# Shift and scale from unsplit float32 ada blocks as the stationary operand

**Profiler page.** How to read it: one execution, slowest core, us unless ns; L and a number is a source line. 1 busy time by engine, 2 the same in 40 slices (tenths; PEclk the granted TensorE clock), 3 DMA queues, 4 the chain that set the end, 5 groups by cost and what they waited for, 6 DMA issues and landing times.

```text
span 350.3 us, 3862 instructions; the slowest of 8 cores (342.7 to 350.3 us)
## 1 busy us (share of the span) xinstructions
PE 309.1 (88%) x1396; PEld 242.4 (69%) x1396; DVE 275.8 (79%) x393; ACT 196.5 (56%) x254; POOL 18.5 (5%) x32
## 2 busy tenths in 40 slices
PE   0189987997299999889999999999999999999995
PEld 0156765775188889867777886568788888887754
DVE  0678999979999835757667789885899977977882
ACT  3676644267306046156656586741978858767840
POOL 2000000000000000089100000000000000000000
PEclk9999999899778888868888888887689999999998
DMA  7999968699900698699999958819599999999911
GB/s 182 313 346 335 333 191 237 203 255 324 327 5 1 186 293 302 179 322 334 326 346 312 344 179 233 299 33 298 218 281 311 347 314 357 322 319 352 339 60 60
DMA packets 26230, 90.35 MB, mean 258 GB/s; under 512 B 3042, under 2 KB 4194, under 8 KB 26212
## 3 DMA queue, kind: packets, MB, share of 16 engines
q1 hardware_dynamic: 26212, 90.11, 80.4%
HBM read 89.58 MB, written 0.52 MB: 257 GB/s over the span
## 4 chain that ended last, share of the span: by engine, by line
PE 56%; DVE 25%; DMA 11%; ACT 3%; SPq 2%; issue 2%; DVEq 0%; ACTq 0%
PE ps L475 14%; PE ps L476 13%; PE ps L477 13%; DVE w_lo L991 9%; DMA raw<-in_units 8%; DVE acc L1011 4%; DMA ada_t<-in_ada_t 3%; PE ps L657 3%; PE ps L642 2%; DVE w_lo L1045 2%; DVE ada_lo L1045 2%; PE ps L650 2%; DVE xT L1058 1%; PE ps L739 1%; SPq L387 1%
## 5 line engine op out<-in xcount | busy, mean ns | idle before, releaser
L991 DVE TENSOR_TENSOR w_lo<-raw,w_hi 128x1024 fp32r<-128x1024 f32 x112 | 132.0, 1226 | 13.2 <-ACT w_hi L806 13.2
L806 ACT ACTIVATE w_hi<-raw 128x1024 fp32r<-128x1024 f32 x112 | 116.3, 1062 | 45.1 <-DMA raw<-in_units 44.4
L475 PE MATMUL ps<-w_hi,hi_h 128*128 128x512 f32 x88 | 38.2, 434 | 12.3 <-DVE w_lo L991 12.3
L1011 DVE SCALAR_TENSOR_TENSOR acc<-ada_r,c_silu,acc 128x1024 f32<-128x1024 f32 x30 | 38.4, 1279 | 3.8 <-DMA ada_r<-in_ada_r 2.9
L476 PE MATMUL ps<-w_hi,lo_h 128*128 128x512 f32 x88 | 37.2, 422 | 0.0
L477 PE MATMUL ps<-w_lo,hi_h 128*128 128x512 f32 x88 | 36.8, 418 | 0.0
L475 PEld LDWEIGHTS ps<-w_hi,hi_h 128*128 128x128 f32 x88 | 18.2, 207 | 18.3 <-DVE w_lo L991 13.8
L475 PE MATMUL ps<-w_hi,aT_hi 128*128 128x512 f32 x64 | 25.8, 403 | 1.7 <-DVE aT_lo L1301 1.0
L475 PE MATMUL ps<-w_hi,h_hi 128*128 128x512 f32 x64 | 26.9, 420 | 0.0
L477 PE MATMUL ps<-w_lo,h_hi 128*128 128x512 f32 x64 | 26.1, 408 | 0.0
L476 PE MATMUL ps<-w_hi,h_lo 128*128 128x512 f32 x64 | 26.1, 408 | 0.0
(11 more groups left out here) (188 smaller groups left out, 561.5 us busy)
## 6 DMA issues: line engine op xcount, KB each, us to landing
raw<-in_units SPq DMA_DIRECT2D x112, 512.0 KB, 9.5
ada_r<-in_ada_r SPq DMA_DIRECT2D x32, 512.0 KB, 10.2
ada_t<-in_ada_t SPq DMA_DIRECT2D x8, 512.0 KB, 11.3
raw<-in_ada_t SPq DMA_DIRECT2D x8, 512.0 KB, 11.7
xT<-in_xT SPq DMA_DIRECT2D x8, 320.0 KB, 8.0
bias<-in_bias SPq DMA_DIRECT2D x8, 192.0 KB, 7.9
pack<-in_pack SPq DMA_DIRECT2D x1, 771.0 KB, 13.9
xn<-in_x SPq DMA_DIRECT2D x1, 512.0 KB, 9.7
```

The lines of the kernel that those rows point to most:

```text
L475: mm(o, xh, wh, start=first, stop=False)
L806: fn(w_hi[s][:], raw[s][:], ACT.Copy).then_inc(hi_done, 1)
L991: TT(w_lo[s][:], raw[s][:], w_hi[s][:].bitcast(F32), ALU.subtract).then_inc(lo_done, 1)
L1011: ins = STT(out=acc[:, m, :], in0=src, scalar=c_silu[:, k, 0:1], in1=acc[:, m, :], op0=ALU.mult, op1=ALU.add)
```

**Old kernel.**

| | before |
|---|---|
| median of 3 runs | 352.93 us (352.57 to 353.55) |
| the profiled execution | 352.03 us, span 350.3 us on its slowest core |
| TensorE busy | 309.1 us, 88% |
| TensorE weight loads | 242.4 us, 69% |
| VectorE busy | 275.8 us, 79% |
| ScalarE busy | 196.5 us, 56% |
| VectorE, low part of one ada block (L1045) | 1.2 us |
| ScalarE, high part of one ada block (L822) | 1.05 us |
| VectorE, copy of one row (L1039) | 0.41 us |
| mean granted TensorE clock, dies 0 and 1 | 0.918 and 0.889 |

**Task.**

```python
silu_c, silu_cc = silu(c), silu(c_ctx)
mod   = silu_c  @ ada_w + ada_b          # (1, 6 * 1024): sh1, s1, g1, sh2, s2, g2
mod_c = silu_cc @ ada_w + ada_b          # the same for the context tokens
h  = rmsnorm(x,   norm1_g) * (1 + s1)  + sh1
hc = rmsnorm(ctx, norm1_g) * (1 + cs1) + csh1
z  = h @ w_in                            # pool input, q, k, v, two gates
kc_, vc_ = split(hc @ w_in[:, KV])
# then: attention and pooling, gates, output projection, squared-ReLU MLP
```

**Change tried.** The 16 ada blocks are no longer split. Each is laid out anew, so that it holds eight 128x128 pieces, and each piece is the stationary operand of one plain float32 matmul whose moving operand is the two silu columns of that feature tile. Eight of them accumulate the shift or the scale of one tile k as columns, in place: the row copy, the turning matmuls and the split of silu fall away. Six blocks are worked off ahead of the K product, two each with k = 1 to 5. The loads are ordered anew: the tokens still come ahead of the first ada block, and the Q units no longer wait for the last ada block. The splits of Q and V units move forward in the program order of VectorE and ScalarE, 8 instead of 11 ada_r blocks are summed during the K product, and ScalarE's square root table is called up early by a dummy Sqrt.

```diff
+T_BEFORE_DIAG = 2
+T_BEFORE_K = 6
+T_WITH_K = (0, 2, 2, 2, 2, 2, 0, 0)
+MODULATED = {1: 3, 2: 4, 3: 5, 4: 6, 5: 7}
-R_WITH_K = (0, 0, 1, 1, 1, 2, 2, 4)
-R_SUMMED = ((0, 1), (0, 2), (0, 3), (4, 5), (6, 7), (0, 7), (0, 7), (0, 7))
-R_FIRST = sum(R_WITH_K)
+R_SUMMED = (0, 0, 1, 2, 4, 5, 6, 7)
+R_FIRST = 11
...
@@ sync engine: order of the loads
+        load_t(T_BEFORE_K - 2)
+        load_unit(U_K)
+        load_t(4)
         sp.wait_ge(acc_zero, 2)
...
-        sp.wait_ge(ada_t_used, ADA_T)
-        for u in range(U_Q, U_V + 2):
+        for u in range(U_Q, U_V):
+            load_r(1)
             load_unit(u)
...
@@ TensorE
-        def ada1(k, halves=range(2)):
-            if k >= 2:
-                pe.wait_ge(mod1_done, k - 1)
-            for half in halves:
-                n = 2 * k + half
-                pe.wait_ge(t_lo_done, n + 1)
-                for e in range(4):
-                    w = slice(e * 2 * P, (e + 1) * 2 * P)
-                    o, c = bank[5 + k % 2][0:4, 0:2 * P], c_parts[:, 4 * half + e, :]
-                    mm(o, c, ada_hi[n % ADA_RING][:, w], start=(4 * half + e == 0), stop=False)
-                    last = mm(o, c, ada_lo[n % T_RING][:, w], start=False, stop=(4 * half + e == KD - 1))
+        def ada1(units):
+            for n in units:
+                k, m = n // 2, n % 2
+                if k >= 3 and m == 0:
+                    pe.wait_ge(mod1_done, k - 2)
+                pe.wait_ge(d_t[n % T_RING], 16 * (n // T_RING + 1))
+                for e in range(KD):
+                    last = mm(bank[ADA_BANKS[k % 3]][:, 2 * m:2 * m + 2], ada_t[n % T_RING][:, e * P:(e + 1) * P],
+                              c_silu[:, e, :], start=(e == 0), stop=(e == KD - 1))
                 last.then_inc(ada_t_used, 1)
-        def turn_ada1(k):
...
-        ada1(0, (0,))
+        ada1(range(T_BEFORE_DIAG))
...
-        ada1(0, (1,))
-        turn_ada1(0)
-        ada1(1)
+        ada1(range(T_BEFORE_DIAG, T_BEFORE_K))
         def before_k(k):
-            if k + 1 < KD:
-                turn_ada1(k + 1)
-            if k + 2 < KD:
-                ada1(k + 2)
+            n = T_BEFORE_K + sum(T_WITH_K[:k])
+            ada1(range(n, n + T_WITH_K[k]))
...
@@ ScalarE
+        fn(rt[:, 50:51], c_sig[:, 0, 0:1], ACT.Sqrt)
-        def t_high(k):
...
@@ VectorE
-        def copy_row(k):
-        def t_low(k):
...
+            if k >= 2:
+                split_to(U_K + k // 2 + 1)
...
+            elif k >= KD - 2:
+                split_to(U_Q + k - (KD - 2) + 1)
+            if k in MODULATED:
+                modulate(MODULATED[k])
+            sum_to(R_SUMMED[k])
+        split_to(U_Q + 3)
+        sum_to(8)
         split_to(U_V)
...
+        split_to(U_V + 1)
         dve.wait_ge(zsum_done, NT)
...
@@ layout of the ada blocks
-    tiles = ada[:, :, 0:2].reshape(2, 4, P, 2, KD, P).transpose(4, 0, 2, 1, 3, 5).reshape(-1, P, 1024)
+    tiles = ada[:, :, 0:2].transpose(3, 2, 1, 0, 4).reshape(-1, P, 1024)
```

More of the change, by code:

```diff
@@ L85 @@
 AX = mybir.AxisListType
-PACK = (("ident", P), ("ones", P), ("norm_g", 2 * KD), ("ada_b", 48), ("sel", 2),
+PACK = (("ident", P), ("ones", P), ("norm_g", 2 * KD), ("ada_b", 48),
         ("cos", BLOCKS * HD), ("sin", BLOCKS * HD), ("k_g", HD), ("q_g", HD),
@@ L91 @@
 PACKED = sum(n for _, n in PACK)
-PACK_FIRST = sum(n for _, n in PACK[:5])
+PACK_FIRST = sum(n for _, n in PACK[:4])
 def places():
@@ L167, in build_in @@
     norm_g = part["norm_g"].rearrange("p (m k) -> p m k", k=KD)
-    sel = part["sel"]
     ada_b, pscale, halo = part["ada_b"], part["pscale"], part["halo"]
@@ L177, in build_in @@
     c_silu = const("c_silu", [P, KD, 2])
-    c_parts = at("c_parts", [P, KD, 4], F32R, off)
-    off += 4 * 4 * KD
     mod1 = const("mod1", [P, 16, 2])
@@ L218, in build_in @@
     q_slots = slice(slot(U_Q), slot(U_Q) + ADA_RING)
-    ada_t = [at(f"ada_t{s}", [P, 1024], F32, F + 20 * KB + 4 * KB * s) for s in range(ADA_RING)] + raw[q_slots]
-    ada_lo = [at(f"ada_lo{s}", [P, 1024], F32R, F + 20 * KB + 4 * KB * s) for s in range(ADA_RING)] + w_lo[q_slots]
-    ada_hi = w_hi[q_slots]
+    ada_t = raw[q_slots] + [at(f"ada_t{s}", [P, 1024], F32, F + 20 * KB + 4 * KB * s) for s in range(ADA_RING)]
     xsq = at("xsq", [P, 2, T], F32, F)
@@ L237, in build_in @@
     sin_k = at("sin_k", [P, BLOCKS, HD], F32, F + 37 * KB)
-    mod_row = at("mod_row", [4, 2, 2, P], F32, F + 18 * KB)
     acc = at("acc", [P, 4, 1024], F32, F + 38 * KB)
@@ L296, in build_in @@
     ada_r_used = sem("ada_r_used")
-    t_hi_done = sem("t_hi_done")
-    t_lo_done = sem("t_lo_done")
-    c_hi_done, c_lo_done = sem("c_hi_done"), sem("c_lo_done")
     sig_done, silu_done = sem("sig_done"), sem("silu_done")
@@ L303, in build_in @@
     ms_ready, root_done, diag_ready, rb_ps = sem("ms_ready"), sem("root_done"), sem("diag_ready"), sem("rb_ps")
-    rb_copied, row_copied, mod1_ps = sem("rb_copied"), sem("row_copied"), sem("mod1_ps")
+    rb_copied = sem("rb_copied")
     mod1_done, gain_ready = sem("mod1_done"), sem("gain_ready")
@@ L339, in build_in @@
     MOD2_BANK = 2
+    SSQ_BANK = 2
+    ADA_BANKS = (5, 6, 7)
     SPANS = ((slice(0, LAT), 0), (slice(LAT, T), 1))
@@ L381, in load_unit @@
                 sp.wait_ge(ada_r_used, ADA_R)
+            elif U_Q <= u < U_V:
+                sp.wait_ge(ada_t_used, T_RING + u - U_Q + 1)
             sp.dma_start(raw[s][:], a["units"][u]).then_inc(d_w[s], 16)
@@ L387, in _ @@
             sp.dma_start(xT[:, n, :], a["xT"][n]).then_inc(d_x[n], 16)
+        load_t(T_BEFORE_K - 2)
+        load_unit(U_K)
+        load_t(4)
         sp.wait_ge(acc_zero, 2)
         sp.dma_start(acc[0:1, GATE1:GATE2 + 1:GATE2 - GATE1, :], a["ada_row"]).then_inc(d_row, 16)
+        load_r(1)
         load_t(2)
[L391 to L395, removed]
-        sp.wait_ge(ada_t_used, ADA_T)
-        for u in range(U_Q, U_V + 2):
+        load_unit(U_K + 1)
+        load_t(2)
+        for _ in range(3):
+            load_t(1)
+            load_r(1)
+        load_t(1)
+        load_unit(U_K + 2)
+        load_r(2)
+        load_unit(U_K + 3)
+        for u in range(U_Q, U_V):
+            load_r(1)
+            load_unit(u)
+        load_unit(U_V)
+        load_r(1)
+        for u in range(U_V + 1, U_P):
             load_unit(u)
@@ L400, in _ @@
         load_r(2)
-        for u in range(U_V + 2, U_GP):
+        for u in range(U_P, U_GP):
             load_unit(u)
@@ L515, in wide @@
             ins.then_inc(w_used, 1)
-        def ada1(k, halves=range(2)):
-            if k >= 2:
-                pe.wait_ge(mod1_done, k - 1)
-            for half in halves:
-                n = 2 * k + half
-                pe.wait_ge(t_lo_done, n + 1)
-                for e in range(4):
-                    w = slice(e * 2 * P, (e + 1) * 2 * P)
-                    o, c = bank[5 + k % 2][0:4, 0:2 * P], c_parts[:, 4 * half + e, :]
-                    mm(o, c, ada_hi[n % ADA_RING][:, w], start=(4 * half + e == 0), stop=False)
-                    last = mm(o, c, ada_lo[n % T_RING][:, w], start=False, stop=(4 * half + e == KD - 1))
-                last.then_inc(ada_t_used, 1)
-        def turn_ada1(k):
[L533 to L537, removed]
+        def ada1(units):
[7 more added lines that the diff above has]
+                              c_silu[:, e, :], start=(e == 0), stop=(e == KD - 1))
+                last.then_inc(ada_t_used, 1)
+        pe.wait_ge(silu_done, 1)
         pe.wait_ge(d_pack, 16)
@@ L542, in _ @@
         for t in range(NT):
-            last = mm(bank[7][:, t:t + 1], xsum[:, t * P:(t + 1) * P], ones[:, 0:1], start=True, stop=True)
+            last = mm(bank[SSQ_BANK][:, t:t + 1], xsum[:, t * P:(t + 1) * P], ones[:, 0:1], start=True, stop=True)
         last.then_inc(ssq_ps, 1)
-        pe.wait_ge(c_lo_done, 1)
-        ada1(0, (0,))
+        ada1(range(T_BEFORE_DIAG))
         for t in range(NT):
@@ L810, in _ @@
         fn(c_sig[:], c_col[:], ACT.Sigmoid).then_inc(sig_done, 1)
+        act.wait_ge(sig_done, 1)
+        fn(rt[:, 50:51], c_sig[:, 0, 0:1], ACT.Sqrt)
         for k in range(KD):
@@ L815, in _ @@
             fn(xsq[:, k % 2, :] if k else xsum[:, :], xT[:, k, :], ACT.Square).then_inc(sq_done, 1)
-        def t_high(k):
[L818 to L824, removed]
         act.wait_ge(ms_ready, 1)
         fn(rt[:, 0:NT], ms[:, 0:NT], ACT.Sqrt).then_inc(root_done, 1)
-        t_high(1)
         act.wait_ge(rb_ps, 1)
         fn(rms_inv[:, :], flat[:, 0:T], ACT.Copy).then_inc(rb_copied, 1)
-        t_high(2)
         for k in range(KD):
+            if k >= 2:
+                split_to(U_K + k // 2 + 1)
             act.wait_ge(xr_done, k + 1)
@@ L836, in _ @@
                    scale=gain1[:, k, c:c + 1]).then_inc(h_full, 1)
[L837 to L841, removed]
+            if k == 0:
+                split_to(U_K + 1)
+            elif k == KD - 2:
+                split_to(U_Q + 1)
+        split_to(U_V)
         act.wait_ge(w_used, U_K + 4)
@@ L849, in _ @@
```

(44 more changed lines are left out.)

**After the run.** Change in run time: +3.3%.

| | before | after |
|---|---|---|
| median | 352.72 us (6 runs, 350.77 to 353.55) | 366.75 us (6 runs, 363.22 to 371.09) |
| ratio | | 1.0334 (95% interval 1.0258 to 1.041) |
| profiled execution | 352.03 us, span 350.3 us | 364.76 us, span 362.9 us |
| VectorE busy | 275.8 us | 254.9 us |
| ScalarE busy | 196.5 us | 180.2 us |

In part of the executions of any of these kernels one die runs at a lower granted clock and the time is longer, so a ratio compares only executions without that (after the change 364.76 and 363.74 us), and where an experiment has too few of them no ratio is given and the stretch ahead of V decides.

What follows compares the result with a forecast made beforehand. The prediction took TensorE's work up to the start of V as the bound: K from 43 to about 91, Q 5.6, V near 96.7, 1.1 us later, less the slow restart, a -0.6 us shift and a little more: 351.8 us, between 346 and 361.

Steps and rivals of the forecast that it cites:

- The start of V moves the end about one for one: From 95.6 us on: TensorE almost never idle, waits some 12 us, so V's start decides the end; predicted 1.1 us later.
- the slow restart at V: After the pause ahead of V: the first eleven matmuls took 4.3 us where 2.6 would do; expected to fall away.
- the pauses ahead of Q and V close: TensorE's idle 2.1 us before Q and 6.7 us before V vanish, as VectorE and ScalarE finish the splits in time.
- 48 matmuls ahead of K at the low pace: Preparation ahead of K: 48 ada matmuls at 0.45 us each, probably slow, so K begins at 43 us against 33.9.
- spells at the low clock: In the K product: 3 us added to the 28 and 17 us of matmuls, so K ends at about 91.
- the strongest way to the other side: In K: each of five narrow bursts lowers the clock, K grows some 11 us, time about 362 us; no separate chance.
- If the preparation runs at the high clock from 31 us on: Ahead of K, faster case: high clock as before the change, V starts 4 us earlier, 348 us; no separate chance.
- the last half microsecond: Behind V's start: a little more gain, unsized, from what VectorE no longer does later, beyond the -0.6 us shift.
- The rival: Theory two of the experiments, ada matmuls ahead of and within K: 128 with two full-block loads each cost that anywhere; no chance given.

**Why the prediction was wrong.**

The prediction said 351.8 us, within 346 to 361, most likely a little faster; measured was 366.75 against 352.72 us.

The main cause is shown: the 128 float32 ada matmuls move only two columns each, under them TensorE's clock stays at or falls back to its low level (1.2 of 2.4 GHz), and the wide matmuls of the K product behind them run at half pace. With the same matmuls, the same weight loads and the same order, but the two columns repeated to 128, the kernel took 345.7 us instead of 366.8, and V started at 88.3 us instead of 113.7.

- **The start of V moves the end about one for one.** Partly right. V started 18.1 us later, the span grew by 12.6. From V on the kernel took 249.2 us at a granted clock of 0.96, against 254.7 at 0.86 before: TensorE was busy for 20 us less, but idle for 14 us more. Of these 5.5 us some 1.7 are the slow restart at V, which fell away as forecast. The link between clock and length also shows on two cores of one execution of another kernel (244.0 us at 0.97, 260.7 at 0.82, for the same work); why the clock was granted more freely here was not isolated. It can hide a gain ahead of V: with only the 80 ada matmuls between the steps of K widened to 128 columns V started 13 to 16 us earlier than after the change, yet the kernel took 361.5 us, where the kernel before took 358.0 on the same chip. The Trainium skill, on the page "TensorE: Matmul & The Clock Gate", in Part 1 on the clock gate, tells of a limiter that takes a die to 13/16 of the clock, 81.2%, when three of its cores run dense matmuls. The trace before shows 0.81 in a stretch at 240 us, which agrees in the figure; no run here shows what sets it or releases it.
- **VectorE and ScalarE get free, so the pauses ahead of Q and V close.** Right for Q (2.2 us gone), half right for V: 2.4 us of 6.7 stayed, since VectorE still splits a V unit late.
- **48 matmuls ahead of K at the low pace, K begins at 43 us.** Right: 41.8, at 0.43 us each.
- **K takes 28 us for 120 wide matmuls, 17 for 80 ada ones, and 3 for spells at the low clock, and ends at 91.** This is the step that failed, and in it the last term. K took 63.8 us and ended at 105.5. At the high pace the two kinds cost 45 us, as reckoned; the spells cost 18.4 in place of 3: five steps (16 ada matmuls and the 15 wide ones behind them) of 10.2 us where a quick one takes 7.03 make 15.9, and the first 15 wide ones at the end of the slow preparation took 6.0 instead of 3.4. The mechanism was named as the strongest way to the other side, priced at 11 us and 362 us, and that too was short. It had been seen in the trace before, where 16 matmuls of one column brought the clock from 0.81 to 0.50 in 3 us. The sum held only 3 us for it, with no row and no reason behind them. The wide matmuls between the bursts do bring the clock back, but only with the last three of 15, just ahead of the next burst.
- **If the preparation runs at the high clock from 31 us on, V starts 4 us earlier and the time is 348 us.** This happened on no core: all eight ran the 48 at the low pace and began K between 41.2 and 41.9 us. What did differ between the cores was K: core 1 of the same execution had quick steps of 7.03 us at first, a K of 55.1 us, and ended at 345.7 us. The slowest core sets the time, and five cores of eight were in the slow cycle from the first burst.
- **The forecast of 351.8 us.** Its sum gives 0.6 us less than the 352.9 us before, that is 352.3; the last half microsecond had no row behind it.

The same page of the Trainium skill, under "Why this matters for your kernels", asks for no long idle gaps of TensorE between bursts of matmuls, lest its clock fall back. Here TensorE had no gap in the whole K product, and the granted clock still fell to 0.50 at the end of a burst and was 0.55 on average over the wide matmuls behind it: being busy with two-column matmuls did not protect it.

The rival, that the matmuls cost what they cost by number and weight loads, explains a part: at the high pace they still cost 0.22 us each. With all 128 in one stretch ahead of K, K took 29.7 us, yet the kernel still needed 364.0, because the 128 stayed slow and took 54.6 us. With 70 of the 80 between the steps of K left out it took 341.0. But with all 128 kept and widened to 128 columns, and so at the high pace from the first burst on, the kernel is ahead of the one before, measured beside it (345.7 against 351.8 us), so the loss against it comes from the clock. Both places count: with only the 48 ahead of K widened, K began 9 us earlier than after the change, but every core had slow steps again, and the slowest started V at 101 us.

**What to carry to other kernels.**

Matmuls that take the large matrix as the stationary operand and move a column or two can keep TensorE fully busy and its clock low, as here, and part of the price falls on the wide matmuls behind them: reckon both at half pace until a trace shows otherwise. Repeating the columns can be nearly free: here 128 columns took about the time of two at the same pace, and the kernel took 21 us less. And when each step of a loop has a slow and a quick phase, look where in the step the clock comes back; three quick matmuls out of 15 look like nearly none.

**What the runs showed of the hardware.**

- A float32 matmul with a 128x128 stationary block and two moving columns took two records of 0.213 us each at the low clock and of 0.109 at the high one; with 128 columns a record took 0.11 at the high one.
- 112 two-column matmuls in a row, 47.6 us, never raised the clock, while with 128 columns the quick pace came within the first 32 records.
- Cores of one execution with the same program locked into different cycles, 7.03 or 10.2 us a step, and stood up to 17 us apart at the end.
- A mixture of narrow and wide matmuls kept the level it found: one step of 6.4 us at 1.00, and steps of 12.8 us at 0.50 after a wait in which the clock fell.
- The granted clock reads 1.00 from the start of these traces although the matmuls there run at half pace, with all 128 ahead of K up to 75 us and beyond; early in a trace the pace of like matmuls tells more than this column.
